# A three-stage transformer layer on eight cores: output waits, norm chains, down weights and the last residual rearranged

**Trace summary.** How to read it: one execution, slowest core, us unless ns; L and a number is a source line. 1 busy time by engine, 2 the same in 40 slices (tenths; PEclk the granted TensorE clock), 3 DMA queues, 4 the chain that set the end, 5 groups by cost and what they waited for, 6 DMA issues and landing times.

```text
span 977.0 us, 16130 instructions; the slowest of 8 cores (972.7 to 977.0 us)
## 1 busy us (share of the span) xinstructions
PE 883.0 (90%) x5802; PEld 480.8 (49%) x5802; DVE 329.9 (34%) x585; ACT 429.5 (44%) x738; POOL 60.6 (6%) x93
## 2 busy tenths in 40 slices
PE   2299999999999988985999999889999999999995
PEld 0134655555444564452555556344365555554454
DVE  2033221222004347513674654265632222210405
ACT  3166211111125557762898896586541111112332
POOL 2100000000000023310000001000000000000000
PEclk9999999999999999977999997999999999999998
DMA  8992768966801098244220209413047523450203
GB/s 183 170 232 36 117 105 125 159 103 101 136 1 38 9 152 159 86 82 88 39 44 2 44 2 145 72 18 70 1 69 133 101 44 60 80 98 1 87 1 130
DMA packets 19932, 81.14 MB, mean 83 GB/s; under 512 B 4240, under 2 KB 6672, under 8 KB 13072
## 3 DMA queue, kind: packets, MB, share of 16 engines
q0 software_dynamic: 12512, 68.23, 41.7%
q1 hardware_dynamic: 7344, 11.89, 3.5%
HBM read 132.60 MB, written 10.49 MB: 146 GB/s over the span
## 4 chain that ended last, share of the span: by engine, by line
PE 73%; ACT 7%; DMA 7%; DVE 6%; issue 5%; POOL 0%; DVEq 0%; ACTq 0%; SPq 0%; POOLq 0%
PE ps L484 20%; PE ps L437 18%; PE ps L445 17%; PE ps L663 4%; DMA ring<-up 4%; PE ps L632 3%; PE ps L557 3%; PE ps L647 2%; ACT R L767 2%; DMA vout<-R 2%; DVE SC L1048 2%; PE ps L578 1%; DMA ring<-wv 1%; PE ps L418 1%; PE ps L401 1%
## 5 line engine op out<-in xcount | busy, mean ns | idle before, releaser
L484 PE MATMUL ps<-R,ring 128*128 128x512 bf16 (+1 forms) x1248 | 237.7, 346 | 0.0
L437 PE MATMUL ps<-R,ring 128*128 128x512 bf16 (+1 forms) x1056 | 217.4, 346 | 11.5 <-ACT R L767 6.7
L445 PE MATMUL ps<-R,ring 128*128 128x512 bf16 (+1 forms) x1056 | 213.4, 345 | 0.0
L776 ACT ACTIVATE SC<-ps 128x512 f32<-128x512 f32 (+1 forms) x132 | 69.4, 526 | 276.2 <-PE ps L437 268.8
L1055 DVE TENSOR_TENSOR R<-ps,SC 128x512 bf16<-128x512 f32 (+1 forms) x132 | 79.4, 602 | 282.2 <-PE ps L445 260.0
L484 PEld LDWEIGHTS ps<-R,ring 128*128 128x128 bf16 x1248 | 122.3, 98 | 104.0 <-issue 2.0
L437 PEld LDWEIGHTS ps<-R,ring 128*128 128x128 bf16 x1056 | 102.7, 98 | 102.5 <-issue 19.2
L445 PEld LDWEIGHTS ps<-R,ring 128*128 128x128 bf16 x1056 | 103.6, 98 | 88.3 <-issue 2.8
L802 ACT ACTIVATE SC<-ps 128x512 bf16<-128x512 f32 (+1 forms) x72 | 37.9, 526 | 137.0 <-PE ps L484 112.9
L1030 DVE TENSOR_TENSOR SC<-R,SC 128x512 f32<-128x512 f32 (+1 forms) x72 | 42.9, 610 | 145.3 <-ACT SC L738 141.1
L961 ACT ACTIVATE R<-ps,small 128x1024 bf16<-128x1024 f32 x64 | 69.2, 1113 | 11.7 <-PE ps L647 10.3
(11 more groups left out here) (118 smaller groups left out, 532.2 us busy)
## 6 DMA issues: line engine op xcount, KB each, us to landing
ring<-up POOLq DMA_DIRECT2D x22, 1024.0 KB, 15.6
ring<-wmod POOLq DMA_DIRECT2D x18, 1024.0 KB, 15.3
ring<-dn POOLq DMA_DIRECT2D x8, 1408.0 KB, 12.8
xTs<-xT POOLq DMA_DIRECT2D x4, 1024.0 KB, 22.1
yT<-xTs SPq DMA_DIRECT2D x16, 256.0 KB, 2.0
ring<-wc POOLq DMA_DIRECT2D x4, 768.0 KB, 18.6
vout<-R SPq DMA_DIRECT2D x10, 256.0 KB, 3.5
kT<-R SPq DMA_DIRECT2D x8, 256.0 KB, 2.1
```

Of the source, the lines that this page charges most:

```text
L437: mm = e.matmul(bank(q % 3, NB[b]), lhsT=w[:, k, 128 * mm_:128 * mm_ + 128], rhs=uB[b][:, k, :], start=(k == 0), stop=(k == 7))
L445: mm = e.matmul(bank(3 + q % 3, NB[b]), lhsT=w[:, k, 256 + 128 * mm_:256 + 128 * mm_ + 128], rhs=uB[b][:, k, :], start=(k == 0), stop=(k = ...
L484: mm = e.matmul(bank(g % 3, NB[b]), lhsT=w[:, k, col:col + 128], rhs=rhs[b][:, k, :], start=(k == 0), stop=(k == nk - 1))
L776: e.activation(out=sil[:, q % 2, 0:NB[b]], in_=bank(q % 3, NB[b]), func=AF.Silu).then_inc(AC.sem, AC("silu", s, q))
```

**Old kernel.**

| what | value |
|---|---|
| median of 3 runs | 981.34 us (980.33 to 982.31) |
| the profiled execution | 978.59 us |
| its span, slowest core (core 6) | 977.0 us |
| spans of the other cores | 972.7 to 976.9 us |
| granted TensorE clock, by core | 0.974 to 0.980 |
| TensorE, busy | 883.0 us (90%), 5802 matmuls |
| VectorE, ScalarE, GpSimd, busy | 329.9, 429.5, 60.6 us |
| DMA | 81.14 MB, GpSimd's queue 41.7% of 16 engines |

**Reference program.**

```python
sh, sc, gt = smg(0)
u = rmsnorm(x, ln_pre[0]) * (1.0 + sc) + sh
x = x + 0.5 * gt * rmsnorm(swiglu(u, f1u, f1d), ln_post[0])
```

**Modification.**

1. VectorE's waits for the `vout` and `kT` transfers go from the head of `conv` to the head of `attention`, behind the lambda operations.
2. `norm(LAST)` goes from the end of ScalarE's attention to behind group 2 of output projection 1.
3. The norm chain of block 2 in q, k, v runs a unit earlier on all engines, and its last four modulations stand ahead of the V tile.
4. In the up-projections the modulations and multiplications of blocks 1 and 2 move a group earlier; the squares do too, but for block 1 of sub-layer 0. The last four sums of block 2 go between a and b of group 9. The residual of sub-layer 1 is added in two parts of four chunks instead of three.
5. At the end of output projection 1, VectorE makes the odd modulations of block 0; `rp_of(1, 1)` goes from group 16 to group 23.
6. Down weights are packed by 128 columns, so that a piece has two contiguous halves; a load over a piece of the first down-projection waits for the group that ends the half that it covers.
7. The last residual on block 2 is made in three parts: chunks 0 to 1 and 2 to 4 on VectorE, 5 to 7 on GpSimd, each one multiplication, one addition and one transfer; ScalarE's queue sends the third.

```diff
-        live = [p for p in live if p not in under] + [(kind, i)]
+        live = [p for p in live if p not in under or p[0] == "dn1" and kind != "wmod"] + [(kind, i)]
...
+        def dn_view(kind, m):
+            lo = PLACE[kind, m // 2] + 2816 * (m % 2)
+            return ring[:, lo:lo + 2816].rearrange("p (k c) -> p k c", k=22)
...
+        LASTX = [(0, 2), (2, 5), (5, 8)]
+        lastn = [SC[:, 2560:3072], SC[:, 3584:4352], SC[:, 4608:5376]]
...
                 for p in AFTER[kind, i]:
-                    e.wait_ge(MM.sem, MM[("piece",) + p])
+                    if p[0] == "dn1":
+                        mid = PLACE[p] + 2816
+                        e.wait_ge(MM.sem, MM["dn", 0, 16 + 2 * p[1] + (lo + PCOLS[kind] > mid)])
+                    else:
+                        e.wait_ge(MM.sem, MM[("piece",) + p])
...
+            c0, c1 = LASTX[2]
+            t_ = lastn[2].rearrange("p (k t) -> p k t", t=256)
+            e.wait_ge(AC.sem, AC["rp", 2, 2])
+            e.tensor_tensor(out=t_, in0=ycF[2][:, c0:c1, :], in1=rp[:, 0, 0:256].unsqueeze(1).to_broadcast([128, c1 - c0, 256]),
+                            op=ALU.mult).then_inc(PO.sem, PO("yn", 2))
+            e.wait_ge(PO.sem, PO["yn", 2])
+            e.tensor_tensor(out=xT[:, c0:c1, 1024:1280], in0=xT[:, c0:c1, 1024:1280], in1=t_,
+                            op=ALU.add).then_inc(PO.sem, PO("x", 2))
...
+                    if q == 9:
+                        pre(s, 2, 4, 8)
...
-                    if q in (3, 9):
-                        pre(s, 1 + q // 6, 4, 8)
+                    if q == 3:
+                        pre(s, 1, 4, 8)
...
-                            if idx == 13:
+                            if idx == 12:
                                 pre(1, 2, 4, 8)
...
-                        if q % 6 == 1:
-                            sqx_of(s, nb, 0, 2)
-                        if q % 6 == 2:
-                            sqx_of(s, nb, 2, 4)
+                        cuts = (0, 2, 4, 8) if (s, nb) == (0, 1) else (0, 4, 8, 8)
+                        if 1 <= q % 6 <= 3:
+                            sqx_of(s, nb, cuts[q % 6 - 1], cuts[q % 6])
                         if q % 6 == 3:
-                            sqx_of(s, nb, 4, 8)
                             rn_of(s, nb)
+                            u_of(s, nb, range(0, 4))
                         if q % 6 == 4:
-                            u_of(s, nb, range(0, 4))
-                        if q % 6 == 5:
                             u_of(s, nb, range(4, 8))
...
                     if s == 1:
+                        if g == 2:
+                            norm(LAST)
...
                         if g == 16:
                             rn_of(2, 0)
-                            rp_of(1, 1)
                             e.wait_ge(DV.sem, DV["acoef", 2])
-                        if g == 17:
-                            u_of(2, 0, [0])
-                        if g in (18, 19, 20):
-                            u_of(2, 0, [2 * g - 35, 2 * g - 34])
-                        if g == 21:
-                            u_of(2, 0, [7])
+                        if g in (17, 18, 19, 20):
+                            u_of(2, 0, [2 * g - 34])
                         if g == 23:
+                            rp_of(1, 1)
                             rp_of(1, 2)
...
-                            if 5 <= idx <= 12:
-                                sqx_of(1, 2, idx - 5, idx - 4)
-                            if idx == 13:
+                            if 4 <= idx <= 11:
+                                sqx_of(1, 2, idx - 4, idx - 3)
+                            if idx == 12:
                                 rn_of(1, 2)
-                            if idx in (14, 15):
-                                u_of(1, 2, [2 * idx - 28, 2 * idx - 27])
+                            if idx in (13, 14):
+                                u_of(1, 2, [2 * idx - 26, 2 * idx - 25])
+                            if idx == 15:
+                                u_of(1, 2, range(4, 8))
                         v_tile(4 * b + h)
-                        if b == 1 and h == 3:
-                            u_of(1, 2, range(4, 8))
...
+            def x_last():
+                e.wait_ge(AC.sem, AC["rp", 2, 2])
+                e.wait_ge(DV.sem, DV["x", 2, 1, 7])
+                for i, (c0, c1) in enumerate(LASTX[0:2]):
+                    t_ = lastn[i].rearrange("p (k t) -> p k t", t=256)
+                    e.tensor_tensor(out=t_, in0=ycF[2][:, c0:c1, :], in1=rp[:, 0, 0:256].unsqueeze(1).to_broadcast([128, c1 - c0, 256]),
+                                    op=ALU.mult).then_inc(DV.sem, DV("yn", 2, 2, i))
+                    x_ = xT[:, c0:c1, 1024:1280]
+                    e.wait_ge(DV.sem, DV["yn", 2, 2, i])
+                    e.tensor_tensor(out=x_, in0=x_, in1=t_, op=ALU.add).then_inc(DV.sem, DV("x", 2, 2, c1 - 1))
...
                         if q % 6 == 3:
-                            xn_of(s, nb, range(0, 4))
-                        if q % 6 == 4:
-                            xn_of(s, nb, range(4, 8))
+                            xn_of(s, nb, range(0, 8))
...
+                    if idx > 12:
+                        xn_of(1, 2, [2 * idx - 26, 2 * idx - 25])
                     if idx > 0:
                         flush(idx - 1)
...
-                    if idx in (14, 15):
-                        xn_of(1, 2, [2 * idx - 28, 2 * idx - 27])
+                xn_of(1, 2, [6, 7])
                 flush(15)
-                xn_of(1, 2, range(4, 8))
...
             def conv():
-                for i in range(4):
-                    e.wait_ge(d_vout[i], 16 * ((13 - i) // 4))
-                for i in range(3):
-                    e.wait_ge(d_kout[i], 16 * 4)
...
             def attention():
                 e.wait_ge(DV.sem, DV["conv", NJ0 - 1, 2])
                 lam_ops()
+                for i in range(4):
+                    e.wait_ge(d_vout[i], 16 * ((13 - i) // 4))
+                for i in range(3):
+                    e.wait_ge(d_kout[i], 16 * 4)
...
-            xn_of(2, 0, range(8))
+            e.wait_ge(DV.sem, DV["acoef", 2])
+            for c in range(8):
+                xn_of(2, 0, [c])
+                if c % 2 == 1:
+                    e.wait_ge(DV.sem, DV["xn", 2, 0, c])
+                    e.tensor_scalar(out=uB[0][:, c, :], in0=xt[:, 1, :], scalar1=acoef[:, 2, 2 * c:2 * c + 1],
+                                    scalar2=modT[:, 2, 2 * c:2 * c + 1], op0=ALU.mult, op1=ALU.add).then_inc(DV.sem, DV("u", 2, 0, c))
             up(2, ycM)
-            for b in range(3):
+            for b in range(2):
                 x_of(2, b, range(8), ycF)
+            x_last()
```

More of the change, by code:

```diff
@@ L299, in _build, with y_out @@
         NT3 = max([NT2] + [k + 1 for k in close2_at])
+        LASTX = [(0, 2), (2, 5), (5, 8)]
+        lastn = [SC[:, 2560:3072], SC[:, 3584:4352], SC[:, 4608:5376]]
+        def y_out(e, c0, c1):
+            e.dma_start(out=yT_o[c0:c1, :, 1024:1280].rearrange("c p t -> p c t"),
+                        in_=xT[:, c0:c1, 1024:1280]).then_inc(d_y[2], 16)
         def sp_prog(e):
@@ L328, in sp_prog @@
             v_out(9)
-            for b, (lo, hi) in enumerate(BLK):
+            for b, (lo, hi) in enumerate(BLK[0:2]):
                 for c in range(8):
@@ L332, in sp_prog @@
                     e.dma_start(out=yT_o[c][:, lo:hi], in_=xT[:, c, lo:hi]).then_inc(d_y[b], 16)
+            for c0, c1 in LASTX[0:2]:
+                e.wait_ge(DV.sem, DV["x", 2, 2, c1 - 1])
+                y_out(e, c0, c1)
             for i in range(3):
@@ L337, in sp_prog @@
             for b in range(3):
-                e.wait_ge(d_y[b], 16 * 8)
+                e.wait_ge(d_y[b], 16 * (8 if b < 2 else 3))
         def pool_prog(e):
@@ L415, in post @@
             def post(s, g):
-                b, m = g // 8, g % 8
+                p, m = g // 8, g % 8
+                n = NB[p]
                 e.wait_ge(AC.sem, AC["sqy", s, g])
-                e.matmul(bank(3 + b, NB[b]), lhsT=ones[:], rhs=sqy[:, g % 2, 0:NB[b]], start=(m == 0),
+                e.matmul(bank(3 + p, n), lhsT=ones[:], rhs=sqy[:, g % 2, 0:n], start=(m == 0),
                          stop=(m == 7)).then_inc(MM.sem, MM("post", s, g))
@@ L432, in up @@
                         if first:
-                            if s == 0 and b == 0 and k % 2 == 1:
-                                e.wait_ge(DV.sem, DV["u", 0, 0, k])
+                            if b == 0 and k % 2 == 1:
+                                e.wait_ge(DV.sem, DV["u", s, 0, k])
                             else:
@@ L483, in out_proj @@
                     for k in range(nk):
-                        mm = e.matmul(bank(g % 3, NB[b]), lhsT=w[:, k, col:col + 128], rhs=rhs[b][:, k, :],
+                        mm = e.matmul(bank(g % 3, n), lhsT=w[:, k, col:col + 128], rhs=rhs[b][:, k, :],
                                       start=(k == 0), stop=(k == nk - 1))
@@ L795, in out_proj @@
```

(28 more changed lines are left out.)

15 lines of the change are left out of this document (8 added, 7 removed).

**Forecast.** TensorE was taken to be busy nearly all the time, losing time in a few hand-over stalls and the slow-clock matmuls behind them. The terms summed to -29.4 us: 949.2 for the profiled execution, 952.0 beside the median, range 946 to 960.5.

**Effect.** Run time went down by 2.7%.

The changed kernel takes **955.26 us** (median of 4 runs, 955.09 to 955.43) beside 981.34 for the kernel before on the same chip (median of 3 runs; a fourth, 1090.37, fell in a slow state and isn't counted): a ratio of 0.9734, with a 95% interval of 0.9715 to 0.9754, or 26.1 us less. The profiled execution took 955.43 us, its slowest core 953.9; between the profiled executions, 978.59 and 955.43, the difference is 23.2 us. The forecast was 952.0 (range 946.0 to 960.5), a ratio of 0.9701: the sign and the range held, the size came out 3.3 us too large, and that distance is outside the interval.

The account below looks back on a forecast made before the run.

Parts of the forecast that it names:

- Part 1: Convolution to attention's head: moving VectorE's output waits lets TensorE enter the attention earlier, -12.6 us after 0.3 us lateness.
- 0.3 us of slack: Attention's head: the last `vout` transfer lands at 451.0, VectorE's first copy wants the buffers at 451.3.
- The lateness of 0.3 us: Attention's head: delay taken for a weight load issued while `vout` is in flight; 0 at best, about 6.5 at worst.
- Rival B: Attention's head: the `vout` wait comes back, 4 us late with 1.7 of slow clock behind: 957.7 us; chance 0.12.
- Part 2: Loads over the first down-projection, by halves: issued earlier, but DMA engines are already full, so only -0.3 us.
- Part 3: Projections q, k, v: block 2's norm chain a unit earlier removes TensorE's wait and slow matmuls, -6.0 us.
- Part 4: Attention's tail: `norm(LAST)` after group 2 frees ScalarE to square group 0; -3.8 and -1.7 of slow clock, -5.5 us.
- Part 5: Output projection's tail and up-projections: earlier modulations, -3.2 and -1.6 us up to up-projection 2, +0.4 and -1.7 in up-projection 1.
- rival A: Shortened waits still end in stretches at clock 0.50, in block 2's norm chain, attention's tail, up-projections' block 1: 959.6 us; chance 0.17.
- Part 6: Last residual split over VectorE and GpSimd: they take turns at SBUF, so the end comes later, +1.1 us.
- E: Attention: entered from a fresh stretch at clock 0.50 and held there, so the kernel is slower: 989.4 us; chance 0.02.
- C: More is given back: `wv` lands early (-4.2) or the last residual runs side by side (-3.6): 947.8 to 948.4; chance 0.12.

Follow-up runs that it names:

- experiment 1: Changed kernel with VectorE's output waits for `vout` and `kT` back at the head of the convolution: 966.49 us, 0.9861 of the kernel before.
- control 1: The changed kernel run again with nothing altered, the first of two repeats: 957.58 us, 0.9752 of the kernel before.
- experiment 2: Changed kernel with loads over the first down-projection waiting for whole pieces again, layout by halves kept: 952.75 us, 0.9724 of the kernel before.
- experiment 5: Changed kernel with `norm(LAST)` back at the end of ScalarE's attention: 965.78 us, 0.9837 of the kernel before.
- experiment 4: Changed kernel with the whole last residual on VectorE, same three parts, all transfers sent by SyncE: 952.80 us, 0.9725 of the kernel before.
- the controls: The changed kernel run again twice, unaltered, beside later runs: 957.58 us (0.9752 of the kernel before) and 954.38 us (0.9731).

**Why the prediction was right, and where it was off.**

- **What bounds the kernel**: right. Each large term was a stop of TensorE and the slow matmuls behind it, and undoing it brought both back: 12.9 to 13.7, 5.3 and 8.2 us for parts 1, 3 and 4.
- **Part 1** (-12.6): the conv stage fell by 12.5, and experiment 1 gave 11.5 back there and 13 in all. The step "0.3 us of slack" took the landing for the risk. On core 4 the slack was 2.6 us, in part because the last transfer was in flight for 15.9 us and not for 17.23. The lateness of 0.3 us measured 0.8, and it is the waits themselves and a later gate. Rival B, a landing that comes too late, was seen on one core of the changed kernel's three profiles (core 1 of control 1): the transfer landed 0.2 us after the second lambda operation, and TensorE waited 1.54 us for 1.28.
- **Part 2** (-0.3): right, experiment 2. The queue gets longer, not earlier.
- **Part 3** (-6.0): the stage fell by 6.2 to 8.1 with part 2 in it, and rose by 5.2 when part 3 alone was undone.
- **Part 4** (-5.5): experiment 5 gives 5.6 in its stage.
- **Part 5** is the part whose terms were mis-sized. Output projection's tail: -2.4 forecast, -1.3 measured, because I followed ScalarE's modulations and not the squares that TensorE needs for its sums in between. Up-projection 1: -1.3 forecast (0.4 and -1.7), between -0.8 and +0.2 measured, since the stop of 1.61 us brings 1.7 us of slow matmuls, which I had left to rival A. Up-projection 2: -2.4 forecast (-0.8 and -1.6), -1.0 to -1.3 measured, with the table load in the middle of the modulations; I named it and still priced it at nothing. These come to 2.7 to 4.0 us short.
- **Part 6** (+1.1): +1.1 on the median core, and experiment 4 shows that three parts on VectorE alone would have gained 0.6. That the number fits so well is luck. The operations took 6.5 us where the sum has 7.3, and from the last of them to the end passed 3.6 us where it has 2.7. (Its terms as written, 975.4 + 2.0 + 0.3, give 977.7 and not 978.1.)
- **The sum**: -29.4 forecast, -26.1 measured by the medians, 3.3 short. The stages of the median core add up to -25.1 in the profile after and to -25.6 and -27.0 in the controls, 2.4 to 4.3 short, and part 5 with its 2.7 to 4.0 covers about that. But the sum was made on the profiled execution, and from the one profiled execution to the other the gain is 23.2 us, 6.2 short. The forecast set beside the median comes closer because the profiled execution before was 2.7 us faster than its median, and that is luck. What lies between -25.1 and -23.2 goes with the wider spread of the cores, since the slowest one counts. Rival A was partly true: in block 1 of both up-projections, but not in parts 3 and 4. E and C didn't happen. (In E, 989.4 belongs to 75 us at the lower level in all, not to 75 more.)

Open: on which cores the clock falls isn't explained by anything in these traces, and experiment 5's last 2.6 us aren't placed.

**What to carry to other kernels.**

Price a stop of TensorE with the slow matmuls that may follow it, even where the chain isn't later: two orders that reached the same matmul at 76.32 us differed by 1.7 us from there, after stops of 1.61 and 0.82. When two faults feed one stop (a late residual and a table load amid the modulations), removing one shows little (0.9 and 1.6 us here, 4.6 without both), so test them together, and change nothing else with them. Waits that are satisfied still cost 0.07 us each on VectorE here, where the engine was on the path. Two elementwise operations that both read SBUF twice gained nothing from being given to VectorE and GpSimd side by side.

**What the runs showed of the hardware.**

The spread between the cores grew, from 4.3 us before to 9.9 us after, since the falls to 0.50 left over now happen on some cores and not on others with the same instructions. Behind the first 40 us, core 4 spent 33.0 us at 0.50 and core 5 11.4; half of the difference is 10.8. Before, the eight cores spent 34 to 44 us there. So the slowest of eight can move less than the median of eight: experiments of 1 to 2 us in one stage didn't show in the time.

In the profiled run after the change, cores 0 to 3 show a third granted clock, with TensorE busy nearly throughout. Two such windows of core 0:

```profile
57.50:72.00 14.50, 14.33 (x55) 5.84 (x55) 4.52 (x7) 9.22 (x15) 0.00 (x0) 0.81 1.03 209
...
648.00:663.00 15.00, 14.91 (x58) 6.27 (x58) 11.00 (x19) 9.15 (x15) 0.00 (x0) 0.82 0.02 3
```

It is in no other profile of this study; output projection 1 of core 0 took 49.2 us in it, for a median of 46.8 in the controls. The Trainium skill (TensorE: Matmul & The Clock Gate, Seeing it yourself) tells of a peak-current limiter that takes a whole die to 13/16 of its clock when three cores of it run dense matmuls, and holds it while the load lasts. The level and the whole die agree. That it holds while the load lasts doesn't: here it came in five stretches of about 15 us on one die, and core 0 stood at 1.00 from 700 to 800 us with TensorE busy for 99.4 of them.
